# Value projection with the tokens stationary, value pages between value units, and transfers ordered by need

**Profiler page.** The page is one execution under the profiler, slowest core; times in us unless marked ns, Lnnn a source line. Parts: engine busy times, 40 slices in busy tenths (PEclk is TensorE's granted clock), DMA queues, the critical chain, the costliest instruction groups (busy, mean ns, idle before and its releaser), DMA issues.

```text
span 1359.7 us, 18348 instructions; the slowest of 8 cores (1343.0 to 1359.7 us)
## 1 busy us (share of the span) xinstructions
PE 1121.9 (83%) x5622; PEld 784.9 (58%) x5622; DVE 968.5 (71%) x1058; ACT 824.6 (61%) x988; POOL 121.6 (9%) x108
## 2 busy tenths in 40 slices
PE   5699968868999987987787787875899987787776
PEld 4499967747899855655444454544555443344333
DVE  6955534576533588997777777777699977778776
ACT  4555323456433376887677676664588876776664
POOL 0601121110000011000000000002000000000000
PEclk9699989788755598999999989897799999999998
DMA  9988774364654499999999999999899999999994
GB/s 273 315 236 241 217 228 176 126 221 164 240 193 155 145 322 338 341 325 340 327 343 339 326 343 340 331 343 330 305 338 344 332 339 343 333 343 336 338 340 168
DMA packets 54252, 390.15 MB, mean 287 GB/s; under 512 B 6208, under 2 KB 6224, under 8 KB 7216
## 3 DMA queue, kind: packets, MB, share of 16 engines
q1 hardware_dynamic: 49072, 354.09, 77.5%
q0 software_dynamic: 4944, 34.85, 8.0%
q10 hardware_dynamic: 144, 0.05, 0.0%
HBM read 387.47 MB, written 1.49 MB: 286 GB/s over the span
## 4 chain that ended last, share of the span: by engine, by line
PE 36%; DMA 33%; DVE 10%; SPq 7%; issue 7%; ACT 7%; POOL 0%; DVEq 0%; ACTq 0%; POOLq 0%
DMA raw<-wdn 18%; PE ps L1427 13%; DMA raw<-wgu 12%; SPq L739 7%; DVE low L1035 6%; PE ps L1489 6%; PE ps L1659 6%; ACT highs L842 5%; DMA raw<-wkv 2%; PE ps L1660 2%; PE ps L1566 2%; PE ps L1524 1%; PE ps L1634 1%; PE ps L1438 1%; PE ps L1404 1%
## 5 line engine op out<-in xcount | busy, mean ns | idle before, releaser
L1035 DVE TENSOR_TENSOR low<-raw,highs 128x1024 fp32r<-128x1024 f32 x700 | 845.8, 1253 | 315.7 <-ACT highs L842 313.5
L842 ACT ACTIVATE highs<-raw 128x1024 fp32r<-128x1024 f32 x700 | 705.1, 1051 | 344.5 <-DMA raw<-wgu 80.4
L1427 PE MATMUL ps<-highs,xs 128*112 128x512 f32 (+1 forms) x784 | 331.9, 423 | 104.7 <-DVE low L1035 84.9
L1427 PE MATMUL ps<-low,xs 128*112 128x512 f32 (+1 forms) x784 | 314.5, 401 | 0.0
L1427 PEld LDWEIGHTS ps<-highs,xs 128*112 128x112 f32 (+1 forms) x784 | 129.6, 165 | 266.4 <-issue 235.3
L1427 PE MATMUL ps<-highs,hid 128*112 128x512 f32 (+1 forms) x352 | 151.5, 430 | 56.9 <-DVE low L1035 56.4
L1427 PEld LDWEIGHTS ps<-low,xs 128*112 128x112 f32 (+1 forms) x784 | 130.8, 167 | 32.9 <-issue 1.9
L1427 PE MATMUL ps<-low,hid 128*112 128x512 f32 (+1 forms) x352 | 143.8, 409 | 0.0
L1427 PEld LDWEIGHTS ps<-highs,hid 128*112 128x112 f32 (+1 forms) x352 | 59.1, 168 | 134.5 <-issue 120.4
L1659 PE MATMUL ps<-mixed,highs 128*128 128x224 f32 x256 | 108.3, 504 | 0.9 <-DVE mixed L1244 0.9
L1659 PEld LDWEIGHTS ps<-mixed,highs 128*128 128x128 f32 x256 | 84.1, 329 | 1.4 <-issue 1.4
(11 more groups left out here) (168 smaller groups left out, 900.2 us busy)
## 6 DMA issues: line engine op xcount, KB each, us to landing
raw<-wgu SPq DMA_DIRECT2D x176, 1024.0 KB, 32.1
raw<-wdn SPq DMA_DIRECT2D x88, 1024.0 KB, 33.9
raw<-wkv SPq DMA_DIRECT2D x32, 1024.0 KB, 7.7
raw<-wq SPq DMA_DIRECT2D x16, 1024.0 KB, 21.8
raw<-wo SPq DMA_DIRECT2D x16, 1024.0 KB, 7.5
raw<-wpool SPq DMA_DIRECT2D x4, 1024.0 KB, 33.0
x_rows<-x SPq DMA_DIRECT2D x4, 560.0 KB, 9.3
raw<-x_units SPq DMA_DIRECT2D x2, 1024.0 KB, 5.5
```

Of the source, the lines that this page charges most:

```text
L842: act.activation(highs[(n - 1) % SPLIT][:, :], raw[slot][:, HALF * k:HALF * k + HALF], ACT.Copy)\
L1035: dve.tensor_tensor(lo, raw[slot][:, HALF * k:HALF * k + HALF], hi.bitcast(F32), ALU.subtract)\
L1427: mm = pe.matmul(ps[bank][0:2 * r, :], stationary[:, c0 + c, :], w, start=(k == 0 and c == 0 and part == 0), stop=(k == last and c == KG - ...
```

**Starting point.**

- time, median of 3 runs: 1353.22 us
- time of the profiled execution: 1361.4 us
- its span, slowest core: 1359.7 us
- TensorE matmuls busy: 1121.9 us (83%)
- TensorE weight loads busy: 784.9 us (58%)
- VectorE busy: 968.5 us (71%)
- ScalarE busy: 824.6 us (61%)
- bytes moved, mean rate: 390.15 MB, 287 GB/s
- chain that ended last: PE 36%, DMA 33%, DVE 10%

**Reference program.**

```python
# layer 0: differential attention; layer 1: pooling mixer; D_MODEL 2048, 8 heads of 2 x 128, page of 128 keys
def diff_attend(q, q_pos, segs, lam, slopes):
    qf = q * (HEAD_DIM ** -0.5)
    for k, _, kp in segs:
        s = einsum('bthjd,bshjd->bhjts', qf, k)
        dist = q_pos[:, None] - kp[None, :]
        scores.append(where(dist >= 0, s - slopes * dist, NEG_INF))
    p = softmax(concatenate(scores, axis=-1), axis=-1)
    a = p[:, :, 0] - lam * p[:, :, 1]
    return sum over segs of einsum('bhts,bshe->bthe', a, v)

for i in range(2):
    up, us = rmsnorm(hp, mix_norm[i]), rmsnorm(hs, mix_norm[i])
    if i == 0:
        q, k, v = diff_qkv(up, w_qkv)        # prompt: 16 meta tokens + 256
        qs, kn, vn = diff_qkv(us, w_qkv)     # sample: 8 sequences of 8 tokens
        k_past, v_past = cache_k[page_table], cache_v[page_table]   # 2048 past keys, 16 pages
        mp, ms = diff_out(o), diff_out(o_s)  # rmsnorm of each head, then @ w_o
    else:
        mp, ms = pool_mix(up, ...), pool_mix(us, ...)
    hp, hs = hp + mp, hs + ms
    hp, hs = hp + swiglu(rmsnorm(hp)), hs + swiglu(rmsnorm(hs))   # w_gate_up, w_down
# out: y of prompt and sample after a final rmsnorm, the new k and v rows, the new pooling states
```

**Modification.** In the value product the tokens become stationary: 112 token columns (high and low part) of the core's own tokens and of the mixed tokens of the head, against 256 columns of the weights, into two banks of token rows. These rows are copied out (`v_out`), then turned and folded by four small matmuls (`v_fold`) and copied to their places (`v_folded`). Twelve of the sixteen value pages move between the halves of the value units. The prompt softmax of seven heads moves between the quarters of the key units. The list of transfers is now sorted by the step that first needs each, and each takes the place that comes free earliest; there are 13 places in place of 14. `mixed` no longer holds a copy of the core's own tokens.

```diff
@@ walk_keys, in the loop over quarters
             yield "quarter", (i, k)
+            h = i - EARLY
+            if h < H - 1:
+                yield ("p_score", "p_bias", "p_exp", "p_weights")[k], h
+            if h and k < 3:
+                yield ("p_turn", "p_high", "p_low")[k], h - 1
@@ walk_values
-    for j in range(2 * NPAGE):
-        yield "page_half", (j // 2, j % 2)
-        for h in range(H):
-            early = [("p_weights", 2 * h), ("p_turn", 2 * h + 2), ("p_high", 2 * h + 3), ("p_low", 2 * h + 4)]
-            late = [("p_score", 2 * h - 5), ("p_bias", 2 * h - 4), ("p_exp", 2 * h - 3)] if h >= 4 else []
...
+    for n in range(MIXING_PAGES):
+        for k in range(2):
+            yield "page_half", (n, k)
+            yield "ahead", 0
+        yield "x_half", (n // 2, n % 2)
         yield "ahead", 0
...
     for v in range(DC):
+        page = MIXING_PAGES + v
         yield "v_half", (v, 0)
         yield "ahead", 0
+        if page < NPAGE:
+            yield "page_half", (page, 0)
+            yield "ahead", 0
+        if v % 2 == 0 and v:
+            yield "v_fold", v // 2 - 1
...
         yield "v_half", (v, 1)
         if v % 2:
-            yield "v_copy", v // 2
+            yield "v_out", v // 2
         yield "ahead", 0
...
+        if page < NPAGE:
+            yield "page_half", (page, 1)
+            yield "ahead", 0
@@ v_half on TensorE
                     for c in range(first, first + KG):
-                        tokens = mixed[:, c, 0:h + 2:h + 1, :]
-                        for j in range(2):
-                            out = ps[TURN["v", h, j][0]][:, 0:4 * R0].rearrange("p (g t) -> p g t", g=2)
-                            at = VD * (c - first) + P * j
-                            pe.matmul(out, highs[(half - 1) % SPLIT][:, at:at + P], tokens, start=(c == 0), stop=False)
-                            mm = pe.matmul(out[:, :, 0:R0], lows(slot, HALF * k + at, HALF * k + at + P),
-                                           tokens[:, :, 0:R0], start=False, stop=(c == DC - 1))
+                        at = VD * (c - first)
+                        parts = highs[(half - 1) % SPLIT][:, at:at + VD], lows(slot, HALF * k + at, HALF * k + at + VD)
+                        for bank, tokens in ((own, xq[:, c, :]), (both, mixed[:, c, h, :])):
+                            for part, w in enumerate(parts):
+                                mm = pe.matmul(ps[bank][0:2 * R0, 0:VD], tokens, w, start=(c == 0 and part == 0),
+                                               stop=(c == DC - 1 and part == 1))
                     mm.then_inc(half_used, 1)
+                elif what == "v_fold":
+                    out, done = take((what, n))
+                    wait_free(pe, ("own", n))
+                    wait_free(pe, ("mixed", n))
+                    for f in range(4):
+                        mm = pe.matmul(out[:, R0 * f:R0 * f + R0], rows[n % 4][0:2 * R0, P * f:P * f + P],
+                                       folds[0][0:2 * R0, :], start=True, stop=True)
+                    mm.then_inc(done, 1)
@@ the plan of the transfers
-def _plan_slots():
-
-    slot, count, before, had, arrived, fresh = {}, {}, {}, {}, {}, {}
-    turns = list(range(RAW))
-    for item in STREAM:
-        turns = MORE_FROM.get(item, []) + [at for at in turns if at not in LESS_FROM.get(item, [])]
...
+def _plan_stream():
...
+    stream = sorted(needed, key=lambda item: needed[item])
+    slot, count, before, arrived = {}, {}, {}, {}
+    for item in stream:
+        if needed[item] > early_end and free_from[PROB_SLOT] < homes[PROB_SLOT]:
+            free_from[PROB_SLOT], had[PROB_SLOT] = homes[PROB_SLOT], ("home", PROB_SLOT)
+        able = [at for at in free_from if at != PROB_SLOT or released[item] < early_end or needed[item] > early_end]
+        at = min(able, key=lambda at: free_from[at])
+        assert free_from[at] < needed[item]
+        key = (item[0] == "p", at)
+        arrived[key] = arrived.get(key, 0) + 16
+        slot[item], count[item], before[item] = at, arrived[key], had[at]
+        free_from[at], had[at] = released[item], item
+    return stream, slot, count, before
```

More of the change, by code:

```diff
@@ L83 @@
 KEY_PAGES = [0] * EARLY + [2] * (NPAGE + EARLY - DC) + [1] * (2 * (DC - EARLY) - NPAGE)
-X_BEHIND = {10: 0, 13: 1}
-X_AFTER = {20: (0, 0), 24: (0, 1), 28: (1, 0), 31: (1, 1)}
 TAIL_KEY = 10
[L87 to L97, removed]
-assert sum(KEY_PAGES) == NPAGE
[L100 to L103, removed]
-def _plan_slots():
-    slot, count, before, had, arrived, fresh = {}, {}, {}, {}, {}, {}
-    turns = list(range(RAW))
-    for item in STREAM:
-        turns = MORE_FROM.get(item, []) + [at for at in turns if at not in LESS_FROM.get(item, [])]
[L112 to L128, removed]
+MIXING_PAGES = 4
+assert sum(KEY_PAGES) == NPAGE
+PROB_SLOT, TURN_SLOT, MIXED_SLOTS, OWN_SLOT, VALUE_SLOT = RAW, RAW + 1, [RAW + 2, RAW + 3], RAW + 4, RAW + 5
 PHASES = ("q", "wo", "gu0", "dn0", "pool", "gu1", "dn1")
@@ L238, in walk_values @@
     yield "new_score", 0
[L239 to L242, removed]
+    yield "p_score", H - 1
+    yield "p_bias", H - 1
     yield "probs_weights", 0
[L244 to L247, removed]
+    yield "p_exp", H - 1
     yield "probs_turn", 0
[L249 to L251 removed]
+    yield "p_weights", H - 1
+    yield "p_turn", H - 1
     yield "probs_turn", 1
[L253 removed]
+    yield "p_high", H - 1
+    yield "p_low", H - 1
     yield "probs_turn", 2
[L255 to L269 removed]
+    for n in range(MIXING_PAGES):
[3 more added lines that the diff above has]
+        yield "x_half", (n // 2, n % 2)
+        yield "ahead", 0
+    heads = {DC - 3: "head_square", DC - 2: "head_rate", DC - 1: "head_split"}
     for v in range(DC):
+        page = MIXING_PAGES + v
         yield "v_half", (v, 0)
         yield "ahead", 0
[L273 removed]
+        if page < NPAGE:
[3 more added lines that the diff above has]
+            yield "v_fold", v // 2 - 1
+        if page == NPAGE:
             yield "past_out", 0
@@ L278, in walk_values @@
         if v % 2:
-            yield "v_copy", v // 2
+            yield "v_out", v // 2
         yield "ahead", 0
-        if v % 2:
-            yield "v_add", v // 2
-        if v == 0:
+        if v % 2 == 0 and v:
+            yield "v_folded", v // 2 - 1
+        if page < NPAGE:
+            yield "page_half", (page, 1)
+            yield "ahead", 0
+        if page == NPAGE - 1:
+            yield "past_rows", 0
+        if page == NPAGE:
             yield "past_set", 0
-        if v == DC - 4:
+        if v == DC - 3:
             yield "head_sum", 0
-    yield "head_square", 1
 def walk_out():
-    rest = {0: [("head_sum", 1), ("head_rate", 1)], 1: [("head_split", 1)]}
+    rest = {0: [("v_fold", H - 1), ("v_folded", H - 1), ("head_square", 1)], 1: [("head_sum", 1), ("head_rate", 1)],
+            2: [("head_split", 1)]}
     for what, n in walk("wo"):
@@ L322, with slot_of @@
 assert next(AHEAD) == HALF_AT[("w", U_WO + 2), 0]
+def _plan_stream():
+    last = len(ATTENTION)
+    needed = {("w", U_Q): -2, ("w", U_Q + 1): -1}
+    released = {("w", u): last + u - U_WO for u in range(U_WO, U_END)}
+    place = {}
+    for at, (what, n) in enumerate(ATTENTION):
+        place[what, n] = at
+        if what == "split":
+            needed.setdefault(n[0], at)
+        elif what == "turn":
+            needed.setdefault(("p", n[0]), at)
+            released["p", n[0]] = at
+        elif what == "tail":
+            needed["t", 0] = released["t", 0] = at
+        for item, _ in halves_of(what, n):
+            released[item] = at
+    needed |= {("w", u): last + u - U_WO for u in range(U_WO + 2, U_END)}
+    early_end = place["probs_turn", 0]
+    homes = {PROB_SLOT: place["past_out", 0], TURN_SLOT: place["x_half", (1, 1)], OWN_SLOT: last, VALUE_SLOT: last + 6}
+    homes |= {at: last for at in MIXED_SLOTS}
+    free_from = {at: -3 for at in list(range(RAW)) + [PROB_SLOT]} | {at: homes[at] for at in homes if at != PROB_SLOT}
+    had = {at: ("home", at) if at in homes and at != PROB_SLOT else None for at in free_from}
+    stream = sorted(needed, key=lambda item: needed[item])
[11 more added lines that the diff above has]
+    return stream, slot, count, before
+STREAM, SLOT, ARRIVAL, SLOT_HAD = _plan_stream()
+def slot_of(item):
+    return SLOT[item], ARRIVAL[item]
 PX_BANKS = (0, 1, 6, 7)
-V_BANKS = ((0, 1), (6, 7))
 TURN, SIGNAL = {}, {}
@@ L337, in turn @@
         count[bank] += 1
-        signals[bank] += use[0] != "v"
+        signals[bank] += use[0] not in ("own", "mixed")
         SIGNAL[use] = signals[bank]
@@ L375, in _plan_banks @@
             elif what == "v_half" and n[0] % 2 == n[1] == 0:
-                for j in range(2):
-                    turn(("v", n[0] // 2, j), V_BANKS[n[0] // 2 % 2][j])
+                turn(("own", n[0] // 2), n[0] // 2 % 2)
+                turn(("mixed", n[0] // 2), 6 + n[0] // 2 % 2)
+            elif what == "v_fold":
+                turn((what, n), n % 2)
```

(81 more changed lines are left out.)

52 lines of the change are left out of this document (26 added, 26 removed).

**Forecast.** TensorE was taken to bound the changed part, at clock 0.50. Stages gain 63 us, less 6 for the key stage and 5 for buffers leaves 52, rounded up to 58 for the mixed order: 1295 us, range 1262 to 1330 us.

**Effect.** Change in run time: -5.2%.

The kernel takes 1283.73 us (median of 5 runs) against 1350.76 us for the kernel before in the same series: a ratio of 0.9481, 95% interval 0.9429 to 0.9532, or 67 us less. A ratio that comes with an interval compares means. Where kernels are compared with one another, ratios of medians are used, and they lie up to 0.004 off: 0.950 for the kernel after.

The account below looks back on a forecast made before the run.

Parts of the forecast that it names:

- the clock as the main term: Value product: TensorE, busy all the time at granted clock 0.50, was expected to run at the high clock, 1.00.
- The new shapes as what lifts the clock: Value product: 512 matmuls of 256 columns, resembling the nearest dense stretch in length and density, were expected at the high clock.
- 27 us of added work: Value stage: twelve value pages moved in between, 24 halves of 1.14 us, added to 72 us of value matmuls on TensorE.
- The price of a matmul: Value product: 0.14 us for each new matmul, 72 us for 512, against 0.21 us each and about 110 us before.
- The stages: Pages, prompt product and value product: 38 us ahead plus 105 us, together 143 us against 206 us, giving 63 us.
- the mixed order that fills the transfers: Page stage: its half-idle DMA gets filled by the mixed order, so 52 us gained was rounded up to 58 us.
- The key stage: Key stage: the prompt softmax turns move there from the page stage and cost about 6 us of matmuls.
- Buffers filled in advance: End of value stage: a balanced stage hands over perhaps six fewer filled buffers, 3.1 us each; 5 us taken off.
- The way to be slower: Value stage: clock stays at 1.2 GHz, value matmuls take 144 us, kernel near 1375 us; slower by over 1% had 0.05.

**Why the prediction came out right, and which step was wrong.**

**The main cause.** Before, the value product ran at a granted clock of 0.50 (1.2 GHz) for 108 us while TensorE was busy in 107.65 of them; after, the stretch with the pages in between runs at 1.00. With a single edit to the kernel before, which widens the second matmul of each pair from 112 to 224 columns, the clock in that stage was 0.96 and the kernel took 0.9659 of its time, 43 us less, though it multiplies more. With both the old shapes and the old place of the pages put back into the new kernel, the clock was 0.50 again and it took 1338.4 us, 0.9916 of the kernel before. (With the old shapes put back, the new kernel does as many matmuls but yields other value rows than the reference; such kernels serve for their times alone.)

**Time and direction.** 1295 us was forecast in a range of 1262 to 1330 us, and 1283.7 us was measured. The direction and the clock as the main term were right.

**The new shapes as what lifts the clock: enough, but not needed.** The prediction had the clock rise because the 256-column matmuls resemble an earlier dense stretch. They can do that: with all pages put ahead of the value units, the new shapes alone ran at 0.95. But the kernel did not need them. With the old shapes in the new order the time was 0.9475 of before, against 0.9481 with the new ones, and with 512-column matmuls of the page halves between the value halves the old shapes ran at 1.00. The prediction saw the pages only as 27 us of added work and never as a second way to the same clock.

**What the clock does at the edge of the stage.** In every one of these kernels TensorE also folds the past rows, in 32 matmuls of 8 columns, about 2 us into the value product or some 5 us behind the last page half, and on most cores the clock falls to 0.50 with them. What differs is what follows. The new shapes are back at 1.00 within about 10 us, in the kernel after (from 378 us) and with the pages first (from 338 us), and so is the widened pair in the kernel before. The old shapes with no page between stay at 0.50 for 106 and 108 us. Whether the pages lift the clock of the old shapes, or only put this fold off until behind them, is not separated: no run moved the fold alone.

**The price of a matmul.** 0.14 us each was taken from the earlier dense stretch of 280 columns, 72 us in all. They start every 0.117 us, 60 us in all. At equal clock the new form saves nothing: two old matmuls take 0.22 us at 1.00, two new ones 0.23 us. The 0.21 us of an old one was the clock. A page half was priced at 1.14 us, as in the kernel before; it takes 0.93 us.

**The stages.** The pages, the prompt product and the value product were put at 143 us in place of 206 us. They take 133.1 us (259.0 to 392.1) in place of 206.0 us (264.5 to 470.5): 73 us gained, where 63 were expected. Both pieces were a little too dear: 31 us ahead of the first value half for 38 us, and 102 us for 105 us. The prediction also added 6 us for the mixed order that fills the transfers. With the new shapes and all pages first the kernel took 1301 and 1305 us, 0.960 of before in place of 0.950, so the mixed order is worth about 13 us; on the trace this is part of the 73 us.

**The key stage: the step that failed.** It was charged 6 us for the moved softmax, and it ended 5.5 us earlier instead (3 us by the medians over the cores, 257.5 in place of 260.6 us). The plan of the transfers is the part of the change that the prediction gave no term: with only this plan changed in the kernel before, the first half page came at about 246 us in place of about 260 us, and the kernel took 0.9875 of its time (0.9793 to 0.9957). In the kernel before ScalarE waited 21.5 us for key weights between 130 and 250 us (the longest wait 13.5 us), and in the kernel after no such wait is left. With the softmax moved in and one place fewer, the first half page comes at 255 to 259 us over the cores of the kernel after, about 11 us of those 14 us later; that is more than the 6 us forecast, but hidden behind this gain. That it is the softmax that takes them, and not the one place fewer, was not tested.

**Buffers filled in advance.** 5 us were taken off because the slow stage had filled more buffers than a balanced one. Nothing was given back: from the last value matmul to the end it is 889.2 us before and 890.2 us after.

**The sum.** On the traces the stages give 73 us, the key stage 5.5 us and the rest -1 us, together 77 us, where 58 us were forecast. The medians differ by 67 us, as the traced execution before was 10 us above its median. So the errors were all to the careful side, and the time came within 12 us of the forecast without one error hiding another.

**The way to be slower** (the clock stays at 1.2 GHz, 1375 us) did not come true, and it was priced too high. Where the clock of the kernel after was at 0.50 for a few microseconds (373 to 376 us), the new matmuls started every 0.21 us, which makes 109 us for all 512 where 144 us were assumed. With the old shapes and the clock at 0.50 the rest of the change was still worth 0.8%: that is the 1338.4 us.

**What was not separated.** The prompt softmax was not moved alone. The kernel before with the wide second matmul and the planned transfers took 0.9576, and the new kernel with its pages first 0.960, on two runs each, so its place, together with the stationary tokens, brings nothing that these runs can show.

On the clock, the Trainium skill ("TensorE: Matmul & The Clock Gate", What's actually happening) states that "the default state is throttled, and activity releases the throttle", with two levels, 1.2 and 2.4 GHz. The two levels agree with the long stretches here, 0.50 and 1.00; that activity releases the throttle does not hold for the old pairs, which stayed at 0.50 with matmuls busy in 107.65 of 108 us. Its table under Why this matters for your kernels advises against idle gaps of TensorE to keep the throughput; here that was not enough, as this stretch had hardly any, and the measurement decides.

**What to carry to other kernels.**

Read the granted clock of each stretch before costing anything in it: a TensorE that is busy all the time at 0.50 is paid at twice the price of its work, and its durations must not be carried over to a new shape. Where a dense stretch of short matmuls runs at the low level, try the cheapest lift first. Here wider moving operands did it, even with useless columns, and the order with wide matmuls of another task in between did it too. When two parts of a change may each lift it, undo them singly and together, since undoing one alone can show nothing: here each alone cost 0 and 13 us, and both cost 57 us. And give every part of a change a term: the plan of the transfers had none and was worth 11 to 17 us.

**What the runs showed of the hardware that was not expected.**

- A busy record is no guard for the clock. A stretch of 224- and 112-column matmuls with 128 x 128 weight loads, busy in 107.65 of 108 us, had clock 0.50; the same stream with 224 and 224 columns had 0.96 over 41 us, and the narrow one mixed with 512-column matmuls 1.00 over 67 us.
- At clock 1.00 a pair with 224 and 112 columns takes 0.22 us, and so does a pair with 224 and 224. At 0.50 the narrower pair takes 0.43 us.
- One and the same stream can run at either level. With the old shapes in the new order, the pairs take 0.22 us between the pages, 0.43 us after a wait of 1.8 us and 32 matmuls of 8 columns, and 0.22 us again after four matmuls of 336 columns, on seven of eight cores; on the eighth they stay at 0.43 us.
- After such a fall 256-column matmuls returned to 1.00 by themselves, having run at 0.50 for some 5 to 10 us; the pairs of 224 and 112 columns did not in 106 and 108 us.
